# Mixture-of-experts stage of a fused two-block kernel: from 16 or more counted chunks per layer to 13 fixed ones, three of them shared by two experts each

### What does this kernel compute?

```python
N_EXPERTS = 16; TOP_K = 2; D_EXPERT = 256        # SEQ = 512, D_MODEL = 1024, DEPTH = 2

def hier_moe(h, rg_w, rg_b, re_w, re_b, w_gate, w_up, w_down):
    t = h.reshape(-1, shape[-1])
    g_prob = jax.nn.softmax(t32 @ rg_w + rg_b, axis=-1)
    g_p, g_idx = lax.top_k(g_prob, 1)
    e_logits = (t32 @ re_w + re_b).reshape(n_tok, N_GROUPS, EXPERTS_PER_GROUP)
    e_sel = jnp.take_along_axis(e_logits, g_idx[:, :, None], axis=1)[:, 0]
    top_p, top_i = lax.top_k(jax.nn.softmax(e_sel, axis=-1), TOP_K)
    weights = g_p * (top_p / jnp.sum(top_p, axis=-1, keepdims=True))
    comb = jnp.sum(one_hot(g_idx * EXPERTS_PER_GROUP + top_i, N_EXPERTS) * weights[..., None], axis=1)
    def step(acc, xs):
        wg, wu, wd, cw = xs
        y = (jax.nn.silu(t @ wg) * (t @ wu)) @ wd
        return acc + y.astype(jnp.float32) * cw[:, None], None
    acc, _ = lax.scan(step, zeros, (w_gate, w_up, w_down, comb.T))
```

### What does the change do?

All 16 experts are ranked: those with more than 64 tokens, and experts 0 to 3 whatever they have, come first. The first ten ranks get a chunk of 128 slots each; the last six get 64 slots each, two experts to a chunk, in the last three chunks of the layer. In a shared chunk the products are issued twice, once for each expert with its own weights: 64 stationary columns, the full moving width, and the result in the lower or upper 64 partitions of the same bank. The order and the number of chunks are now fixed (13), so the loops are unrolled, and only the expert numbers are read from registers. Tokens past an expert's slots go to a second, unpipelined loop of up to nine overflow chunks with a weight load of their own, whose count is read on every engine after the 13 chunks; each engine steps through its nine iterations, and the product that turned the further chunks' slots into token numbers has moved from the start of every layer into that loop's preparation. Each expert's weights are still loaded once, through the same four buffers; an expert's load waits for the chunk that used its buffer. The gathers of a shared chunk are two, of 64 rows. The computation of ranks, bases and capacities on VectorE replaces that of chunk counts.

The core of the diff:

```diff
-CHUNKS = (TOP * S + EXPERTS * (P - 1)) // P
-THR = CHUNKS + 1
+FULL, HALF = 10, 64
+PAIRED = EXPERTS - FULL
+STATIC = 4
+ORDER = "FFFFFFFFFFPPP"
+PARTS, ROWS = [], []
+for kind in ORDER:
+    done_f = sum(1 for p in PARTS if len(p) == 1)
+    done_p = len(PARTS) - done_f
+    if kind == "F":
+        PARTS.append(((done_f, 0, P),))
+        ROWS.append(P * done_f)
+    else:
+        PARTS.append(((FULL + 2 * done_p, 0, HALF), (FULL + 2 * done_p + 1, HALF, P)))
+        ROWS.append(P * FULL + P * done_p)
+RUNS = len(PARTS)
+USES = [r for parts in PARTS for r, _, _ in parts]
+RUN_OF = {r: c for c, parts in enumerate(PARTS) for r, _, _ in parts}
+MOVES = EXPERTS - STATIC
+LOADED = 32 * EXPERTS // EXP_BUFS
+GATHERED = [16 * sum(len(parts) for parts in PARTS[b::2]) for b in range(2)]
+OVER_AT = P * RUNS
+LAST_END = ROWS[-1] + P
+OVER = 9
+YS_ROWS = P * (RUNS + OVER)
...
+            def load_expert(l, u):
...
+            def load_expert(l, u):
+
+                b = u % EXP_BUFS
+                if u >= EXP_BUFS:
+                    sp.wait_ge(yc_half[1], RUNS * l + RUN_OF[USES[u - EXP_BUFS]] + 1)
+                if USES[u] < STATIC:
+                    e = slice(USES[u], USES[u] + 1)
+                else:
+                    e = ds(ranked_expert(sp, USES[u]), 1)
+                sp.dma_start(gu_w[b], rows(d["w_gu"][l][e])).then_inc(exp_loaded[b], 16)
+                sp.dma_start(down_w[b], rows(d["w_dn"][l][e])).then_inc(exp_loaded[b], 16)
...
+                for u in range(4, EXPERTS):
+                    load_expert(l, u)
+
+                sp.wait_ge(plan_ready, 2 * l + 2)
+                n = overflow(sp)
+                sp.wait_ge(yc_half[1], RUNS * l + RUNS)
+                with sp.Fori(0, OVER) as m:
+                    with sp.If(m < n):
+                        e = sp.value_load(plan[0:1, ds(m + EXPERTS, 1)], min_val=0, max_val=EXPERTS - 1)
+                        sp.wait_ge(ov_stored[l], 16 * m + 16)
+                        sp.sem_inc(waited, 1)
+                        sp.dma_start(gu_w[0], rows(d["w_gu"][l][ds(e, 1)])).then_inc(ov_w[l], 16)
+                        sp.dma_start(down_w[0], rows(d["w_dn"][l][ds(e, 1)])).then_inc(ov_w[l], 16)
...
+                moved = [0]
+
+                def gather(c):
+                    b = c % 2
+                    for i, (r, lo, hi) in enumerate(PARTS[c]):
+                        if r < STATIC:
+                            where_from = idx[0:hi - lo, r:r + 1]
+                        else:
+                            j = 2 * b + i
+                            e = ranked_expert(pool, r)
+                            nc.gpsimd.tensor_copy(idx1[:, j:j + 1], idx[:, ds(e, 1)]).then_inc(idx_moved, 1)
+                            moved[0] += 1
+                            pool.wait_ge(idx_moved, MOVES * l + moved[0])
+                            where_from = idx1[0:hi - lo, j:j + 1]
+                        pool.indirect_dma_start(xg[lo:hi, b, :], None, d["xs"], bass.IndirectOffsetOnAxis(where_from, 0))\
+                            .then_inc(xg_loaded[b], 16)
...
+                gather(0)
+                gather(1)
+                pool.wait_ge(plan_ready, 2 * l + 1)
+                for c in range(2, RUNS):
+                    pool.wait_ge(xt_ready[1], RUNS * l + c - 1)
+                    gather(c)
...
+                def weights(c):
+                    for r, _, _ in PARTS[c]:
+                        u = USES.index(r)
+                        pe.wait_ge(exp_loaded[u % EXP_BUFS], LOADED * l + 32 * (u // EXP_BUFS + 1))
+
+                def gate_up(c):
+                    b = c % 2
                     for half in range(2):
-                        pe.wait_ge(xt_done[l][half], c + 4)
-                    pe.wait_ge(exp_loaded[l][w], 32 * use)
+                        pe.wait_ge(xt_done[half], (RUNS + 3) * l + c + 4)
+                    weights(c)
                     for k in range(KD):
-                        m = nc.tensor.matmul(psA[:, b, :], xgT[:, b, k, :], gu_w[w][:, k, :],
-                                             start=(k == 0), stop=(k == KD - 1))
-                    m.then_inc(gu_ready[l], 1)
+                        for r, lo, hi in PARTS[c]:
+                            m = nc.tensor.matmul(psA[lo:hi, b, :], xgT[:, b, k, lo:hi], gu_w[USES.index(r) % EXP_BUFS][:, k, :],
+                                                 start=(k == 0), stop=(k == KD - 1))
+                    m.then_inc(gu_ready, 1)
...
-                def down(c, b, w):
-                    pe.wait_ge(ht_copied[l], c + 1)
+                    m.then_inc(ht_ready, 1)
+
+                def down(c):
+                    b = c % 2
+                    pe.wait_ge(ht_copied, RUNS * l + c + 1)
                     for half in range(2):
-                        pe.wait_ge(yc_copied[l], 2 * c + half + 1)
+                        if c:
+                            pe.wait_ge(yc_copied, 2 * RUNS * l + 2 * c + half - 1)
                         for k in range(2):
-                            m = nc.tensor.matmul(psO[:, half, :], hidT[:, b, tile(k)],
-                                                 down_w[w][:, k, half * 512:half * 512 + 512],
-                                                 start=(k == 0), stop=(k == 1))
-                        m.then_inc(yc_half[l][half], 1)
-
-                turn_rows(0, 0, 1, first=True)
+                            for r, lo, hi in PARTS[c]:
+                                m = nc.tensor.matmul(psO[lo:hi, half, :], hidT[:, b, k * P + lo:k * P + hi],
+                                                     down_w[USES.index(r) % EXP_BUFS][:, k, half * 512:half * 512 + 512],
+                                                     start=(k == 0), stop=(k == 1))
+                        m.then_inc(yc_half[half], 1)
...
-                pe.wait_ge(hot_ready, 2 * l + 1)
-                for s in range(TOP * NT):
-                    m = nc.tensor.matmul(psS[:, 1, 0:CHUNKS - EXPERTS], slot_hot[:, s, :], chunk_hot[:, s, EXPERTS:],
-                                         start=(s == 0), stop=(s == TOP * NT - 1))
-                m.then_inc(idx_ready, 1)
...
+                for c in range(RUNS - 2):
+                    turn_rows(c + 2)
+                    turn_hidden(c, c % 2)
+                    gate_up(c + 1)
+                    down(c)
+                turn_hidden(RUNS - 2, RUNS % 2)
+                last_gate(RUNS - 1, range(2))
+                down(RUNS - 2)
+                last_gate(RUNS - 1, range(2, KD))
+                last_up(RUNS - 1)
+                turn_hidden(RUNS - 1, 1 - RUNS % 2)
+                down(RUNS - 1)
+
+                pe.wait_ge(plan_ready, 2 * l + 2)
+                n = overflow(pe)
+                with pe.Fori(0, 1) as z:
+                    with pe.If(z < n):
+                        pe.wait_ge(ov_hot[l], 1)
+                        for s in range(TOP * NT):
+                            m = nc.tensor.matmul(psS[:, 1, 0:OVER], slot_hot[:, s, :], chunk_hot[:, s, :],
+                                                 start=(s == 0), stop=(s == TOP * NT - 1))
+                        m.then_inc(ov_prod[l], 1)
+                        pe.wait_ge(yc_copied, 2 * RUNS * l + 2 * RUNS)
+                with pe.Fori(0, OVER) as i:
+                    with pe.If(i < n):
+                        pe.wait_ge(ov_xg[l], 16 * i + 16)
+                        for k in range(KD):
+                            m = nc.tensor.transpose(psT[:, k // 4, tile(k % 4)], xg[:, 0, tile(k)], ident[:])
+                        m.then_inc(ov_pe[l], 1)
...
+                nc.vector.scalar_tensor_tensor(full, last, float(HALF), static, ALU.is_gt, ALU.max)
+                dve.drain()
+                nc.vector.scalar_tensor_tensor(key, full, -float(EXPERTS), eno, ALU.mult, ALU.add)
+                dve.drain()
+                square = big[:, 0:EXPERTS * EXPERTS].rearrange("p (e j) -> p e j", e=EXPERTS)
+                nc.vector.tensor_tensor(square, along(key, EXPERTS, EXPERTS), each(key, EXPERTS), ALU.is_lt)
...
+                nc.vector.tensor_reduce(rank, square, AX.X, ALU.add)
+                dve.drain()
+                nc.vector.tensor_tensor(square, along(rank, EXPERTS, EXPERTS), each(eno, EXPERTS), ALU.is_equal)
+                dve.drain()
+                nc.vector.tensor_tensor(square, square, along(eno, EXPERTS, EXPERTS), ALU.mult)
+                dve.drain()
+                nc.vector.tensor_reduce(perm, square, AX.X, ALU.add)
+                dve.drain()
+                nc.vector.tensor_copy(plan[:, 0:EXPERTS], perm)
...
+                    last = cnt[:, NT, :]
+                    nc.vector.tensor_scalar(cap, rank, float(FULL), float(P), ALU.is_lt, ALU.mult)
+                    nc.vector.scalar_tensor_tensor(base, rank, float(FULL), rank, ALU.min, ALU.add)
+                    dve.drain()
+                    nc.vector.tensor_scalar(cap, cap, float(HALF), None, ALU.max)
```

(162 more changed lines are left out.)

259 lines of the change are left out of this document (104 added, 155 removed).

### Where does the old version spend its time?

The page is one execution under the profiler, slowest core; times in us unless marked ns, Lnnn a source line. Parts: engine busy times, 40 slices in busy tenths (PEclk is TensorE's granted clock), DMA queues, the critical chain, the costliest instruction groups (busy, mean ns, idle before and its releaser), DMA issues.

```text
span 2022.0 us, 25679 instructions
## 1 busy us (share of the span) xinstructions
PE 1977.7 (98%) x9120; PEld 1075.8 (53%) x9120; DVE 762.4 (38%) x1660; ACT 561.9 (28%) x1227; POOL 730.7 (36%) x1057
## 2 busy tenths in 40 slices
PE   9999999999999999999999999999999899989998
PEld 6545556655465455566554556545445444445444
DVE  1344433333202344333464638435322411334234
ACT  3234332215112343322152316422111311122110
POOL 1767676757575767676300121001101000001001
PEclk9999999999999999999999999999999999989999
DMA  7332434242355333433754220118996521139995
GB/s 289 113 123 84 161 105 152 89 177 102 133 177 165 142 122 123 141 115 109 276 215 163 78 83 1 64 38 325 386 368 227 222 83 42 63 132 363 368 366 201
DMA packets 74030, 337.95 MB, mean 167 GB/s; under 512 B 8712, under 2 KB 11206, under 8 KB 59334
## 3 DMA queue, kind: packets, MB, share of 16 engines
q1 hardware_dynamic: 41688, 216.98, 28.7%
q0 software_dynamic: 27920, 103.82, 14.6%
q10 hardware_dynamic: 4320, 15.73, 1.9%
HBM read 292.47 MB, written 44.04 MB: 166 GB/s over the span
## 4 chain that ended last, share of the span: by engine, by line
PE 91%; DVE 4%; DMA 2%; issue 2%; ACT 1%; DVEq 1%; PEldq 0%; SPq 0%; PEld 0%; ACTq 0%; POOLq 0%
PE psA L464 25%; PE psA L1730 10%; PE psA L456 9%; PE psA L1860 9%; PE psA L1767 6%; PE psA L627 5%; PE psSO L1875 5%; PE psT L443 3%; PE psA L505 3%; PE psSO L534 3%; PE psSO L544 2%; PE psT L1841 1%; DVE pool_mem L2707 1%; PE psSO L565 1%; PE psSO L600 1%
## 5 line engine op out<-in xcount | busy, mean ns | idle before, releaser
L464 PE MATMUL psA<-gB,pool_mem 128*128 128x512 f32 x1024 | 455.3, 597 | 0.0
L395 POOL TENSOR_TENSOR pool_mem<-pool_mem,cs 128x256 f32<-128x256 f32 x448 | 269.6, 635 | 125.6 <-DMA pool_mem<-in_mod_w 125.0
L464 PEld LDWEIGHTS psA<-gB,pool_mem 128*128 128x128 f32 x1024 | 189.5, 190 | 224.2 <-issue 224.2
L399 POOL TENSOR_TENSOR pool_mem<-pool_mem 128x256 f32<-128x256 f32 x336 | 248.9, 769 | 30.9 <-issue 22.9
L1730 PE MATMUL psA<-pool_mem 128*128 128x512 f32 (+1 forms) x528 | 210.4, 558 | 5.7 <-DVE pool_mem L2305 2.3
L1860 PE MATMUL psA<-pool_mem 128*128 128x512 f32 x448 | 196.9, 592 | 0.0
L456 PE MATMUL psA<-pool_mem,gB 128*128 128x256 f32 (+2 forms) x768 | 189.6, 403 | 1.6 <-ACT gB L797 1.6
L456 PEld LDWEIGHTS psA<-pool_mem,gB 128*128 128x128 f32 x768 | 143.9, 190 | 43.5 <-issue 7.1
L1730 PEld LDWEIGHTS psA<-pool_mem 128*128 128x128 f32 x528 | 100.5, 192 | 109.7 <-issue 99.5
L1681 POOL DMA_INDIRECT pool_mem<-xs_scratch,idx x4 | 3.9, 966 | 364.3 <-DVE idx L2439 363.7
L1860 PEld LDWEIGHTS psA<-pool_mem 128*128 128x128 f32 x448 | 82.9, 190 | 93.7 <-issue 93.7
(11 more groups left out here) (334 smaller groups left out, 2494.6 us busy)
## 6 DMA issues: line engine op xcount, KB each, us to landing
pool_mem<-in_w_gu SPq DMA_DIRECT2D x32, 2048.0 KB, 10.0
pool_mem<-in_mod_w POOLq DMA_DIRECT2D x56, 1024.0 KB, 7.8
pool_mem<-in_w_dn SPq DMA_DIRECT2D x32, 1024.0 KB, 13.6
pool_mem<-in_w_qk SPq DMA_DIRECT2D x24, 1024.0 KB, 4.9
ys_scratch<-pool_mem ACTq DMA_DIRECT2D x30, 512.0 KB, 9.8
ys_scratch<-pool_mem POOLq DMA_DIRECT2D x1, 12288.0 KB, 44.9
pool_mem<-in_odd_w_in SPq DMA_DIRECT2D x5, 2048.0 KB, 13.7
pool_mem<-in_w_out SPq DMA_DIRECT2D x4, 2048.0 KB, 8.4
```

Of the source, the lines that this page charges most:

```text
L395: nc.gpsimd.tensor_tensor(wm[:, b, k], wm[:, b, k], c_all[:, k].to_broadcast([P, MCH]), ALU.mult)
L399: nc.gpsimd.tensor_tensor(wm[:, b, k], wm[:, b, k], wm[:, b, n + k], ALU.add)
L464: m = nc.tensor.matmul(psA[:, n % 2, :], w(i), src[:, k, :], start=(i == 0), stop=(i == len(ks) - 1))
```

### How fast was the old version?

| | before |
|---|---|
| time, median of 3 runs | 2025.09 us (2023.55 to 2025.58) |
| span of the profiled execution | 2022.0 us |
| PE busy | 1977.7 us, 98% of the span |
| VectorE, ScalarE, GpSimd busy | 762.4, 561.9, 730.7 us |
| DMA | 337.95 MB, mean 167 GB/s |
| expert weight loads | 32 of 2048 KB (median 10.0 us from issue to landing) and 32 of 1024 KB (13.6 us) |
| stores of chunk results | 30 of 512 KB (9.8 us) |

### What happened to the run time?

The kernel now needs 2.0% more time.

The changed kernel takes 2065.91 us (median of 4 runs, 2064.27 to 2068.77) against 2024.69 us before: a ratio of 1.0205, 95% interval 1.0191 to 1.022. It is 41 us slower, where 2017 us was forecast. The span of the profiled execution is 2067.2 us, 45 us over that of before.

What follows compares the result with a forecast made beforehand. TensorE was taken to set the pace in the expert layers, with DMA close behind (share 0.98). Per layer -36.1 + 26 + 6 = -4 us, -8 us in all, gave 2017 us, range 1988 to 2050.

Steps and rivals of the forecast that it cites:

- what a chunk is worth: Expert layers: full chunks start 11.39 us apart on TensorE, so three chunks fewer remove 34.2 us a layer.
- pairs overlap: Shared chunks: a pair's two 64-column products overlap, argued from the router's 32-column strips, 88 ns each against 262 ns.
- the waits for weights: Three shared chunks: TensorE waits 1, 8.5 and about 16.5 us for late loads, 26 us a layer.
- 6 us a layer for the clock, the overflow loop and VectorE's longer chain together: Expert layers: lower clock behind waits, nine skipped iterations and a longer VectorE chain add 6 us a layer.
- The strongest rival: Paired experts over 64 tokens: one unpipelined overflow chunk a layer, some 25 us each, gives 2067 us; slower overall 0.35.
- strips that don't overlap: Shared chunks: 64-column products of a pair run without overlap, as bad as overflow chunks (2067 us); slower overall 0.35.

### Why was the prediction wrong?

**The main cause.** The change is 41 us slower for two reasons. Three chunks that need two experts' weights each stand one behind the other at the end of a layer, while the four weight buffers come free only as chunks end. TensorE therefore waits 67.9 us for weights in the two layers, and this, with the slower clock behind the waits, more than eats the 68 us (6 chunks at 11.39 us) of work that goes away: with 16 chunks and all else of the change the kernel took 2053.4 us, with the 13 chunks 2065.9, 12.5 us more. The other 28 us are additions that have nothing to do with the shared chunks: with 16 chunks but without the overflow loop, and with VectorE's chain moved to where that engine waits anyway, it took 2020.5 us in place of 2053.4. That these 33 us are more than 28 fits the 3.7 us of a product that the change takes away.

**Right: what a chunk is worth, and that pairs overlap.** The prediction priced a chunk at 11.39 us and took two 64-column products for one full one, from 32-column strips in the router. The full chunks of the change still start 11.39 us apart (1413.40 and 1424.80 us). With the paired weights cut to an eighth, a shared gate and up product that had no wait before it took 7.09 us at a granted clock of 1.00, where a full one takes 7.03 us; in the change itself a shared down product took 3.62 us, a full one 3.60. The Trainium skill (TensorE: Matmul & The Clock Gate, Part 3: Packing small matmuls) says the same of products in different column tiles, that they run concurrently, and gives 2.38 times for three tiles of 32 columns; these traces agree in kind, with the pairs near twice.

**Right in place, too small in size: the waits for weights.** The prediction named all three of a layer and had them at 1, 8.5 and 16.5 us, 26 in all. They were 3.1, 11.2 and 19.5 us in the first layer, 33.8 us: 7.8 us too little a layer. Its term was bytes over bandwidth, 7.8 us for an expert's 3.15 MB and 15.7 us for two. The chain of waits of the changed kernel shows from issue to use 11.5 us for one (issued at 1522.1, product at 1533.65) and 19.1 us for two (1546.8, 1565.9):

```profile
1522.12 0.34 SPq L1610
1522.64 10.88 DMA pool_mem<-in_w_dn
1533.52 0.14 issue
1533.65 8.95 PE psA L1904 x32
...
1546.78 0.34 SPq L1610
...
1549.02 16.75 DMA pool_mem<-in_w_dn
1565.77 0.14 issue
1565.90 1.97 PE psA L1940 x8
```

So some 3.5 us lie outside the weights' bytes at 403 GB/s. About 1.3 us of them are the store of 512 KB that goes on beside (the DMA moved 6.82 MB from 1546.7 to 1566 us, 6.29 MB of it weights); some 2.2 us from issue to use are left beside the bytes. The prediction allowed 0.8 us beside the weights of the last pair. That this part doesn't shrink with the weights' bytes, the kernel with an eighth of the paired weights (2018.5 us) shows: 4.9 us of wait in place of 11.2, and 6.8 in place of 19.5. The Trainium skill (DMA: Bandwidth & Descriptors, Anatomy of one DMA) puts a fixed 2.0 us, most of it the receipt of the last byte, beside bytes at 436 GB/s, in a fit for DMAs from GpSimd; an estimate from that page is 9.2 us for one expert and 16.4 us for two. The trace has more than that for these loads from SyncE's queue with the store beside them, 11.5 and 19.1 us.

**The step that failed: 6 us a layer for the clock, the overflow loop and VectorE's longer chain together.** They came to about 24 us in the first layer: 6.7 us, 5.2 us and 12 us of clock. The prediction gave no working for the 6 us, and these 18 us a layer are more of the miss than the 7.8 us of the waits.
- VectorE. The operations that find the tokens' places had stood between the copies of chunk 0's rows and chunk 1's, from 1382.0 to 1386.6 us, and only the combination weights behind chunk 0's hidden rows, from 1391.0 to 1396.7 us. Now both stand there in one piece, from 1392.3 to 1404.6 us, and the copies of rows and hidden rows that TensorE needs come behind them. The timeline of DVE, before and after:

```profile
1382.01 0.21 DVE L2465 SCALAR_TENSOR_TENSOR pool_mem<-pool_mem 128x64 f32<-128x64 f32 x1
...
1386.65 1.36 DVE L2499 TENSOR_SCALAR pool_mem<-psT,amul,mT 128x128 f32<-128x128 f32 x4
```

```profile
1392.32 0.17 DVE L2541 TENSOR_SCALAR pool_mem<-pool_mem 128x16 f32<-128x16 f32 x1
...
1405.99 0.41 DVE L2627 COPY pool_mem<-psSO 128x256 f32<-128x256 f32 x1
```

Chunk 0's down product waited 6.7 us, as the gate and up product that should cover the 12.3 us lasts 7 us. The prediction said only that the chain grows longer, and not where it stands in VectorE's order.
- The overflow loop. With a count of zero, its set-up and nine skipped iterations stand where TensorE was idle for 5.2 and 4.5 us at the end of the two layers, with nothing left to hide them. With 16 chunks in each layer this wait was there with the loop, 9.6 us in the two layers, and gone in the kernel that had neither the loop nor VectorE's chain in that place.
- The clock. Behind each wait the granted clock was down for part of the next products: the down product behind the wait at chunk 0 took 6.01 us where it takes 3.60, the shared gate and up products 9.91 and 8.95 in place of 7.09, the last one's first part 1.97 in place of 1.08 and the down product with it 5.58 in place of 3.70, and the first product behind the loop 5.67 in place of 3.70. That is 2.4 + 2.8 + 1.9 + 0.9 + 1.9 + 2.0 = 11.9 us in this layer. The granted clock averaged 0.60 from 1406.5 to 1412.3 us, 0.71 from 1507.8 to 1517.7 and 0.60 from 1565.9 to 1573, between full speed (2.4 GHz) and half of it (1.2 GHz). It fell while TensorE stood idle: in the longest wait, which began at 1546.4 us, it was still 1.00 to 1550 us and 0.50 from 1552 us to the end of the wait.

The same sum with what was measured: from chunk 0's first transposes to the first ones behind the experts, 36.1 us are saved against 33.8 us of waits for weights, 6.7, 5.2 and 9.9 us of clock (2.0 of the 11.9 come later), which is 19.5 us slower. The trace has 18.9 us: 188.6 us before (1378.72 to 1567.28), 207.4 after (1382.25 to 1589.68). The layer also begins 3.5 us later in this execution, 2.7 of them ahead of the router's last product, and what made them isn't known.

**The strongest rival had the right time by luck.** The prediction named overflow chunks as the strongest way to a slower kernel and put it at 2067 us. The measured 2065.9 us lies beside that, but no such chunk ran: there are 32 loads of each kind of weights, as before. The 25 us a chunk in that time weren't measured. Its other way, strips that don't overlap, wasn't it either: the pairs do overlap.

**Is it the bandwidth, whatever the order?** For most of it, no. With the shared chunks four places apart the same kernel took 2027.2 us, 39 us less, with 27.4 us of waits in place of 67.9. Without the overflow loop and with VectorE's chain moved as well it took 2003.6 us, a ratio of 0.989 to before (0.9873 to 0.9908): that is what of the saving can be had with these bytes and four buffers in this order. What remains there, 35.1 us of waits, is mainly bytes. In the first layer's first four waits (8.4, 2.3, 3.2 and 2.5 us) the DMA was busy throughout, with 425, 363, 445 and 369 GB/s; only in the last, 2.1 us, was it nearly done. The kernel before had the DMA busy at a share of 0.99 from 1391 to 1540 us, so the bytes were a second limit just behind TensorE, and the 13 chunks need the same weights. The order still costs something on top: from 1441 to 1449 us of this kernel the DMA moved 12 GB/s, as no buffer was free. More buffers weren't tried.

### What carries over to other kernels?

When work items are merged, the data that they need isn't: write down, for each load, which release it waits for and how long before its use that comes, and price it from issue to landing as the trace has it, not by bytes alone. Where the DMA is nearly full before the change, the time for the bytes is a floor that less work for TensorE doesn't lower. An item that needs two of four buffers is better placed between items that need one. And when a helper chain is moved on a second engine, compare it with the one product of TensorE that must cover it; here every gap of 3 us or more in front of TensorE was paid again in part, in clock.

### What did the runs show of the hardware?

- Two products of 64 stationary columns and 512 columns each, into the two halves of a bank's partitions, took 7.09 us for eight pairs against 7.03 us for eight full products: the second of a pair is all but free.
- Waits of 3 to 20 us in front of TensorE were followed by products that took a further 1.9 to 2.8 us each, at a mean granted clock of 0.60 to 0.78; in the first layer 11.9 us behind five waits.
- A load of 384 KB, an eighth of an expert, issued as its buffer came free with a store of 512 KB beside it, still left TensorE waiting 4.9 us; the whole 3 MB left it waiting 11.2 us.
- Where a loop of nine iterations stands, none of which does anything, with the read of its count, TensorE was idle for 4.5 to 5.2 us before its next work.
